# Expert loops of 26 steps, with 28 small experts instead of 20, in another order

**Profiler page.** One profiled execution on the slowest core, in us unless ns is written; L12 is line 12 of the kernel. 1 busy time (PEld: TensorE's weight loads), 2 busy tenths in 40 slices (PEclk: granted clock), 3 DMA queues, 4 the chain that ended last, 5 costly groups with the idle time before them and its releaser, 6 DMA issues.

```text
span 1533.1 us, 22377 instructions
## 1 busy us (share of the span) xinstructions
PE 1389.4 (91%) x9007; PEld 687.2 (45%) x9065; DVE 591.3 (39%) x1308; ACT 326.1 (21%) x618; POOL 105.9 (7%) x158
## 2 busy tenths in 40 slices
PE   4799798889999999889899988897999999998994
PEld 1345556434444444344444445473454444443441
DVE  1125625323333343333446255353334334333333
ACT  1101422112212122121310334211122122211222
POOL 3400000000000000000221053100000000000002
PEclk9999989999999999999999999999999999999997
DMA  9997653699999999999995445729999999999993
GB/s 323 364 340 250 246 219 138 284 385 419 419 405 418 411 419 419 399 406 382 387 292 187 148 165 179 285 114 371 387 419 417 411 419 404 419 402 411 419 416 125
DMA packets 106247, 514.53 MB, mean 336 GB/s; under 512 B 9577, under 2 KB 10772, under 8 KB 56096
## 3 DMA queue, kind: packets, MB, share of 16 engines
q1 hardware_dynamic: 100112, 498.03, 82.0%
q0 software_dynamic: 6032, 15.06, 3.0%
HBM read 507.68 MB, written 2.24 MB: 333 GB/s over the span
## 4 chain that ended last, share of the span: by engine, by line
PE 68%; DMA 20%; DVE 5%; ACT 3%; issue 2%; SPq 2%; POOL 0%; DVEq 0%; ACTq 0%
PE bank L1127 25%; DMA big<-in_w_up_dram 17%; PE bank L742 10%; PE bank L1150 7%; PE bank L1115 6%; PE bank L1159 5%; PE bank L730 4%; DMA big<-in_w_in_attn_dram 2%; PE bank L1071 2%; PE bank L757 2%; DMA big<-in_w_ada_dram 1%; SPq L507 1%; PE bank L1080 1%; PE bank L710 1%; ACT big L1361 1%
## 5 line engine op out<-in xcount | busy, mean ns | idle before, releaser
L1127 PE MATMUL bank<-big 128*32 128x512 f32 (+2 forms) x2304 | 407.7, 614 | 52.0 <-DMA big<-in_w_up_dram 50.3
L1127 PEld LDWEIGHTS bank<-big 128*32 128x32 f32 (+2 forms) x2304 | 137.4, 128 | 317.0 <-issue 317.0
L1150 PE MATMUL bank<-big 128*32 128x512 f32 (+1 forms) x1152 | 204.4, 597 | 0.0
L742 PE MATMUL bank<-big,hT 128*128 128x512 f32 (+1 forms) x416 | 177.1, 586 | 8.1 <-DMA big<-in_w_in_attn_dram 5.2
L1115 PEld LDWEIGHTS bank<-onehot,big 128*128 128x128 bf16 x2688 | 151.2, 98 | 44.4 <-issue 44.4
L1115 PE MATMUL bank<-onehot,big 128*128 128x128 bf16 x2688 | 168.4, 219 | 0.0
L1422 ACT ACTIVATE big<-bank,sl 128x512 bf16<-128x512 f32 x108 | 74.2, 687 | 348.0 <-PE bank L1150 348.0
L1863 DVE TENSOR_TENSOR big<-big,bank 128x256 f32<-128x256 f32 x56 | 23.6, 421 | 318.7 <-ACT big L1414 318.7
L1159 PE MATMUL bank<-big,back 128*128 128x512 bf16 x594 | 137.3, 379 | 3.1 <-issue 0.3
L1889 DVE SCALAR_TENSOR_TENSOR xn<-bank,sl,big 128x512 f32<-128x512 f32 x108 | 81.1, 751 | 128.1 <-ACT big L1422 128.1
L742 PEld LDWEIGHTS bank<-big,hT 128*128 128x128 f32 x416 | 79.8, 193 | 103.9 <-issue 96.9
(11 more groups left out here) (314 smaller groups left out, 1068.4 us busy)
## 6 DMA issues: line engine op xcount, KB each, us to landing
big<-in_w_gate_dram SPq DMA_DIRECT2D x128, 1024.0 KB, 11.5
big<-in_w_up_dram SPq DMA_DIRECT2D x128, 1024.0 KB, 13.7
big<-in_w_down_dram SPq DMA_DIRECT2D x128, 1024.0 KB, 14.1
big<-in_w_ada_dram SPq DMA_DIRECT2D x23, 2048.0 KB, 11.9
big<-in_w_in_rec_dram SPq DMA_DIRECT2D x8, 2048.0 KB, 11.7
big<-in_w_in_attn_dram SPq DMA_DIRECT2D x4, 2048.0 KB, 16.4
big<-in_w_out_attn_dram SPq DMA_DIRECT2D x2, 2048.0 KB, 11.1
big<-in_w_out_rec_dram SPq DMA_DIRECT2D x2, 2048.0 KB, 12.0
```

Source lines behind the costliest of these rows:

```text
L742: mm = pe.matmul(bk[:, 0:w.shape[2]], hT[:, c, g * P:(g + 1) * P], w[:, c, :], start=(c == 0), stop=(c == KC - 1))
L1127: mm = pe.matmul(gub[r, :], hg[:, b, c, r], gu_slot[RING[l][(n0 + q) % U]][:, :, c, :], start=(c == 0), stop=(c == KC - 1))
L1150: mm = pe.matmul(yb[half][r, :], hsT[:, f, r], d_slot[(n0 + q) % U][:, f, half * 512:(half + 1) * 512], start=(f == 0), stop=(f == 1))
```

**Timings so far.**

| | before |
|---|---|
| median of 3 runs | 1536.05 us (1535.72 to 1536.11) |
| span of the profiled execution | 1533.1 us |
| TensorE (PE) busy | 1389.4 us, 91% |
| VectorE (DVE) busy | 591.3 us, 39% |
| ScalarE (ACT) busy | 326.1 us, 21% |
| moved by DMA | 514.53 MB, mean 336 GB/s |
| chain that ended last | PE 68%, DMA 20% |
| of it, gate and up product (L1127) | 25% |
| of it, DMA of the up weights | 17% |

**Computes.**

```python
def moe(x, w_router, router_bias, w_gate, w_up, w_down, ws_gate, ws_up, ws_down):
    scores = sigmoid(xt @ w_router)                    # 64 experts
    _, idx = lax.top_k(scores + router_bias, 8)        # 8 experts for each token
    gate = take_along_axis(scores, idx, axis=-1)
    gate = gate / sum(gate) * 2.5
    # for every expert e, on the tokens that chose it
    hb = silu(xb @ w_gate[e]) * (xb @ w_up[e])
    yb = hb @ w_down[e]
    # each token: the sum of gate * yb over its 8 experts, plus one shared expert
```

**Modification.** The string that gives the kinds of the steps is replaced. All other constants follow from it.

```diff
-SEQUENCE = "TMMTTTTTMTTTTMTTTTMDMMTTMTDQ"
+SEQUENCE = "TMMDMMTMTTMMTTTMMMTTTTMMDQ"
 WIDTHS = {"T": [64, 64], "D": [128], "M": [64, 32, 32], "Q": [32] * 4}
```

**Predicted.** The prediction took weight transfers to bound both expert loops, 480 us each against 421 of TensorE. Shortfalls of 11.5 and 7.8 us gave a 19 us ceiling; recovering about two thirds, 12 us, gave 1524 us, range 1515 to 1533.

**Effect.** Run time stayed within half a per cent, up by 0.27%.

The change made the kernel a little slower: 1542.9 us (median of 12 runs, 1537.26 to 1548.14) against 1538.28 us (12 runs, 1535.72 to 1542.22). The ratio is 1.0027, with a 95% interval of 1.0014 to 1.0040. The profiled execution after the change took 1544.08 us (span 1542.1); that of before 1536.11 us (span 1533.1), near the lowest of its 12 runs.

The account below looks back on a forecast made before the run.

Parts of the forecast that it names:

- the weights set the pace: Two expert loops: 480 us of transfer each against 421 of TensorE after the change; most of 65 us saved becomes waiting.
- the ceiling: Both expert loops: every slice's shortfall from 419 GB/s taken as time, 19 us; about two thirds, 12 us, recovered.
- The first term of the prediction's sum: Slices 9 to 19 of the profile: their shortfall from 419 GB/s, taken as time, put at 11.5 us.
- the clock's price: TensorE in the loops: more idling lowers its granted clock, but with 59 us to spare per loop, little harm expected.
- the rival: Follow-up forecasts, steps of three: ring makes the gaps; with spare products 1.002 to 1.004, alternating above 1562 us; no chance given.
- an expert newly given 32 columns: One of eight such experts overflows: its layer rereads all 64, at least 480 us, about 2,010 us total; slower overall 0.07.

**Why the prediction was wrong.**

Predicted were 1524 us, 12 us less than the 1536 us that the kernel before had then taken; measured were 1542.9 us against its 1538.28. The main cause: both kernels are held by the weight transfers in the expert loops, so the two TensorE steps taken away from each loop became waiting time, 45 us of the 65; and the longer waits let TensorE's clock fall to the 1.2 GHz level, so that the next gate and up product released its weight buffers late and the transfers stood still in turn. With the waits filled by spare products, whose results are overwritten, so that the clock stayed up, the changed kernel went from 1542.9 to 1536.7 us.

- That the weights set the pace, so that most of the 65 us of TensorE taken away would turn into waiting, was right. TensorE's waits for the gate and up weights grew from 50.3 to 95.5 us. Three kernels with the same bytes and with spare products in the waits took 961.8 us (the changed order), 961.1 us (the same 26 steps with steps of two and three experts alternating) and 962.0 us (the order before) in the two loops of their profiled executions, against 962.1 us in the kernel before.
- The step that failed first is the ceiling: each slice of the profile's page in which the transfers ran below their best rate of 419 GB/s was read as idle time, 19 us in the two loops, and two thirds of it, 12 us, were to be recovered by fewer steps. They were not. By the same sum the changed kernel has 25 us, and with its clock held up by spare products it still has 19; the alternating order with spare products, the best one tried, has 16. (The first term of the prediction's sum is 11.6 and not 11.5 us, which changes nothing.) What else makes these slices fall short was not found.
- The step that turned a standstill into a loss is the clock's price, put at next to nothing: "it has 59 us to spare per loop, so I expect little harm". The spare time is a sum over the loop; the harm is local. After a long wait a gate and up product mostly took 8.35 to 9.95 us instead of 7.07, and the next loads into its buffers cannot be issued before it ends. The profile of the kernel before has 6 such products, which lost 12 us together, that of the changed one 17, which lost 36. So the 65 us came back as 45 us of waiting and 24 us of slower products, 69 us together, and the loops became 6 us longer. In the alternating order, where 20 products were slow, the rate fell to 143 and 119 GB/s behind a late gate and up product and the late down product of its step, and the kernel took 1573.7 us; with spare products the rate in the same two places was 418 and 274 GB/s, and the kernel took 1539.7 us.
- That this harm is real is shown by experiment. With spare TensorE products in the waits and nothing else changed, the changed kernel went from 1.0027 to 0.9980 of the kernel before (0.9967 to 0.9992), and the alternating order from 1.0207 to 1.0012. So the rival, that steps of three block the ring of four weight buffers whatever the clock, does not explain these losses. The ring is a limit close behind: with most of the down weights left out of the transfers, a step of three still began 19.6 to 22.8 us after another one, where TensorE alone needs 16.2, and the two steps fewer were worth 16 us and not 64.
- That the clock is the whole difference between the two kernels is not shown. Spare products made the kernel before faster as well, to 1534.8 us (0.9967, with 0.9952 to 0.9981). With spare products in both, the order of 26 steps is 1.9 us behind instead of 4.6, with intervals that overlap.
- That an expert newly given 32 columns might have more than 32 tokens and send the layer through all experts again, about 2,010 us, did not come about.

The Trainium skill's page "TensorE: Matmul & The Clock Gate", section "HAM oscillation — how this bites in real kernels", describes this pattern: a wait for DMA between bursts of matmuls drops the clock, and each burst begins slowly. The trace agrees: granted clock 0.50 after a wait of 5.10 us, and a product of 9.15 us instead of 7.07. In that page's case the price is TensorE's own time; here TensorE had time to spare, and the price was the late release of buffers to the transfers.

Two things stay open. The kernel before gained about 5 us from spare products, and its profiled loops, 962.0 us, do not show where; its slower runs are those with the lower mean clock (a median of 1542.9 us at 0.965 or less, 1537.2 us at 0.969 or more), which points to the clock there too. And of the 9.0 us between the two profiled spans 3.0 lie outside the loops, in code that did not change; single executions of one kernel differ by as much.

**What to carry to other kernels.**

When transfers set the pace of a loop, taking compute out of it buys waiting, and the waiting can cost: look at what the waiting engine releases when it starts again, and at its granted clock just then. Slices below the best transfer rate are no measure of what can be won; see which buffer each gap waits for, and whether the new order releases it earlier. A cheap test of such a theory is to fill the waits with work that is thrown away: if the kernel becomes faster, the waits did harm beyond their length.

**What the runs showed of the hardware.**

- More work on TensorE made a kernel faster: spare products of 3.7 to 7.1 us ahead of the steps of three shortened the kernel whose steps of two and three experts alternate from 1573.7 to 1539.7 us.
- Whether the clock falls did not follow from the length of the wait alone. In layer 1 of the kernel before a product took 7.07 us after 2.16 us of waiting and after 3.40 us, but 8.77 after 2.02 us. The lines, from the timeline of TensorE:

```profile
1253.79 7.07 PE L1127 MATMUL bank<-big 128*32 128x512 f32 x64 [2.16 <-DMA big<-in_w_up_dram]
...
1337.88 8.77 PE L1127 MATMUL bank<-big 128*32 128x512 f32 x64 [2.02 <-DMA big<-in_w_up_dram]
...
1391.57 7.07 PE L1127 MATMUL bank<-big 128*32 128x512 f32 x64 [3.40 <-DMA big<-in_w_up_dram]
```
